# One decoder layer on eight cores: a place of its own for tile 0's second-norm rows, and other points for loads and weight casts

### What does this kernel compute?

```python
def hybrid_layer(h, ...):
    u = rms_norm(h, norm_mix_g)
    z_pool, z_q, z_k, z_v, z_gp, z_ga = split(u @ w_in)
    pooled = multiscale_pool(z_pool)
    mixed = einsum("blgc,gcd->blgd", pooled, pool_w)
    y_pool = (mixed * pool_scale) @ w_pool_br
    y_attn = sliding_window_attention(q, k, v, sinks, rel_bias) @ w_attn_br
    merged = sigmoid(z_gp) * y_pool + sigmoid(z_ga) * y_attn
    h = h + merged @ w_out
    u2 = rms_norm(h, norm_mlp_g)
    return h + square(relu(u2 @ w_up)) @ w_down    # then a final rms_norm
```

### What was edited?

The second-norm rows of tile 0 get a buffer of four rows (`ub0`, at SBUF offset 0, where the q weights were), so that no row waits for a store; their four stores go out behind the gate load of tile 2. The pooled sums of tile 1 are loaded ahead of the residual rows of tile 0, which now all wait for the end of tile 0's attention. The cast of the output weights (`ot`) waits for those pooled sums. The MLP casts sit at other points, one for each of tiles 2 to 5, at the first head pair, and up2 behind. The quarters dn1, dn2 and dn3 are cast straight into SBUF at the end of the attention stage, where they were loaded from DRAM before.

```diff
@@ -200,7 +200,7 @@
     out_d = nc.dram_tensor("out", [TOK, D], F32, kind="ExternalOutput").ap()
     q_s, ga_s, gp_s, pooled_s = ([nc.dram_tensor(f"s_{n}{t}", [128, 8, TT], BF16).ap() for t in range(nt)]
                                  for n in ("q", "ga", "gp", "pooled"))
-    mlp_s = {n: nc.dram_tensor("s_" + n, [128, 8192], BF16).ap() for n in ("up3", "dn0", "dn1", "dn2", "dn3")}
+    mlp_s = {n: nc.dram_tensor("s_" + n, [128, 8192], BF16).ap() for n in ("up3", "dn0")}
     scratch = {"q": q_s, "ga": ga_s, "gp": gp_s}
     h2_s = nc.dram_tensor("s_h2", [TOK, D], F32).ap().rearrange("(n p) d -> n p d", p=128)
     u2_s = nc.dram_tensor("s_u2", [TT, D], BF16).ap().rearrange("(n p) d -> n p d", p=128)
@@ -261,6 +261,7 @@
     g2 = S("g2", [128, D], F32, 188 * KB)
     ub2 = S("ub2", [128, 4, D], BF16, 192 * KB)
     pooled = S("pooled", [128, 8, TT], BF16, 196 * KB)
+    ub0 = S("ub0", [128, 4, D], BF16, 0)
     tabM = S("tabM", [128, 2, 512], BF16, 204 * KB)
 
     wup = S("wup", [128, 4, 8, 1024], BF16, 0)
@@ -328,13 +329,12 @@
         names = ["mm", "zeroed", "ident", "ssum", "var", "rsq", "u_row", "consts", "pwT", "pws", "masked", "mmasked", "summed", "presum",
                  "recip", "tsum", "tables", "pooled", "pooled_out", "pooled_in", "ga_in", "merged", "relued", "ssum2", "var2",
                  "rsq2", "u2_row", "tstg", "fss", "fvar", "frs", "final", "g1", "g2", "gfin", "wkv", "wot",
-                 "halo_z", "halo_c", "adds", "xh0", "xh1"]
+                 "halo_z", "halo_c", "u2_out", "adds", "xh0", "xh1"]
         names += sorted({s for s in led.n if s != "mm"})
         sems = {n: st.enter_context(nc.semaphore(n)) for n in names}
         wpool_in = [st.enter_context(nc.semaphore(f"wpool_in{i}")) for i in range(4)]
         x_in = [st.enter_context(nc.semaphore(f"x_in{i}")) for i in range(4)]
         h2_out = [st.enter_context(nc.semaphore(f"h2_out{i}")) for i in range(4)]
-        u2_out = [st.enter_context(nc.semaphore(f"u2_out{i}")) for i in range(2)]
         y_out = [st.enter_context(nc.semaphore(f"y_out{i}")) for i in range(4)]
         turned = [[st.enter_context(nc.semaphore(f"turned{i}_{b}")) for b in range(4)] for i in range(2)]
         turned2 = [st.enter_context(nc.semaphore(f"turned2_{b}")) for b in range(4)]
@@ -487,13 +487,11 @@
             load_q(1)
             load_gp(1)
             sp.wait_ge(sems["pws"], 8)
-            for b in (0, 1, 3, 2):
-                if b == 3:
-                    sp.wait_ge(*ev("mm", "fa", 1, 7))
-                elif b == 2:
-                    sp.wait_ge(*ev("out", "pv", 0, 7))
+            load_pooled(1)
+            sp.wait_ge(*ev("mm", "fa", 1, 7))
+            sp.wait_ge(*ev("out", "pv", 0, 7))
+            for b in range(TB):
                 x_rows(0, b)
-            load_pooled(1)
             sp.dma_start(out=g2[:], in_=gmlp_d.partition_broadcast(128)[:, 0, :]).then_inc(sems["g2"], 16)
             load_ga(1)
             for t in range(1, nt):
@@ -501,8 +499,7 @@
                     load_q(t + 1)
                 else:
                     sp.wait_ge(*ev("mm", "qk", nt - 2, 7, 1))
-                    for i in range(2):
-                        sp.wait_ge(u2_out[i], 32)
+                    sp.wait_ge(sems["u2_out"], 64)
                     for b in range(TB):
                         sp.dma_start(out=u2T[:, :, b * 128:(b + 1) * 128], in_=u2_s[b], transpose=True).then_inc(turned2[b], 16)
                 if t + 1 < nt:
@@ -517,11 +514,13 @@
                 for b in range(TB):
                     if t == 1:
                         sp.wait_ge(sems["u2_row"], b + 1)
-                        sp.dma_start(out=u2_s[b], in_=ub2[:, b % 2, :]).then_inc(u2_out[b % 2], 16)
                     sp.wait_ge(h2_out[b], 16 * t)
                     x_rows(t, b)
                 if t + 1 < nt:
                     load_ga(t + 1)
+                if t == 1:
+                    for b in range(TB):
+                        sp.dma_start(out=u2_s[b], in_=ub0[:, b, :]).then_inc(sems["u2_out"], 16)
             for b in range(TB):
                 store_h2(nt - 1, b)
             for t in range(nt):
@@ -767,17 +766,13 @@
 
                 if t == 0:
                     act.wait_ge(*ev("out", "ot", 0, b, 1))
-                    if b >= 2:
-                        act.wait_ge(sems["ssum2"], b - 1)
-                    else:
-                        act.wait_ge(sems["pooled"], 8 * nt)
-                    out = ub2[:, b % 2, :]
+                    if b == 0:
+                        act.wait_ge(*ev("mm", "q", nt - 1, 7))
+                    out = ub0[:, b, :]
                 else:
                     act.wait_ge(x_in[b], 16 * x_loads("norm2", t))
                     if t > 1:
                         act.wait_ge(turned2[b], 16 * t)
-                    elif b < 2:
-                        act.wait_ge(u2_out[b], 32)
                     elif b == 2:
                         act.wait_ge(*ev("mm", "yp", nt - 1, 7))
                     out = ub2[:, b, :]
@@ -934,9 +929,7 @@
                     dve.wait_ge(sems["rsq2"], t + 1)
                     if t == 0:
                         dve.wait_ge(sems["g2"], 16)
-                if t == 0 and b >= 2:
-                    dve.wait_ge(u2_out[b % 2], 16)
-                out = ub2[:, b % 2, :] if t == 0 else ub2[:, b, :]
+                out = (ub2 if t else ub0)[:, b, :]
                 dve.scalar_tensor_tensor(out=out, in0=xs[:, b, :], scalar=stat[:, 2, b:b + 1], in1=g2[:],
                                          op0=ALU.mult, op1=ALU.mult).then_inc(sems["u2_row"], 1)
 
@@ -1250,17 +1243,18 @@
             for h in range(2):
                 pool.wait_ge(*ev("mm", "fa", h, 7))
                 cast_half(f"ab{h}", wab[:, :, h * 512:(h + 1) * 512], wab_in[h])
+            pool.wait_ge(sems["pooled_in"], 32)
             for h in range(2):
                 cast_half(f"ot{h}", wot[:, :, h * 512:(h + 1) * 512], sems["wot"])
             rsqrt2(0)
-            for name, key in (("up3", ("pv", 1, 7)), ("dn0", ("pv", 2, 5)), ("dn3", ("pv", 3, 3)), ("up1", ("pv", 4, 0)),
-                              ("dn2", ("pv", 4, 6)), ("dn1", ("pv", 5, 3)), ("up0", ("pv", 6, 0))):
+            pool.wait_ge(sems["u2_out"], 64)
+            for name, key in (("up0", ("pv", 2, 0)), ("up3", ("pv", 3, 0)), ("up1", ("pv", 4, 0)), ("dn0", ("pv", 5, 0))):
                 pool.wait_ge(*ev("mm", *key))
                 if name in ("up0", "up1"):
                     cast_mlp(name, wup[:, int(name[2])])
                 else:
                     pool.dma_start(out=mlp_s[name], in_=mlp_d[name]).then_inc(cast[name], 16)
-            pool.wait_ge(*ev("mm", "pv", nt - 2, 7))
+            pool.wait_ge(*ev("mm", "pv", nt - 1, 0))
             cast_mlp("up2", wup[:, 2, 0:6], slice(0, 6))
             pool.wait_ge(*ev("mm", "de", nt - 1, 7))
             cast_mlp("up2", wup[:, 2, 6:8], slice(6, 8))
@@ -1270,11 +1264,11 @@
                 pool.wait_ge(x_in[b], 16 * x_loads("res", nt - 1))
             load_mlp("up3", wup[:, 3])
             load_mlp("dn0", wdn[:, 0])
-            load_mlp("dn3", wdn[:, 3])
+            cast_mlp("dn3", wdn[:, 3])
             pool.wait_ge(*ev("mm", "ya", nt - 1, 7))
-            load_mlp("dn2", wdn[:, 2])
+            cast_mlp("dn2", wdn[:, 2])
             pool.wait_ge(*ev("mm", "ot", nt - 1, TB - 1, 1))
-            load_mlp("dn1", wdn[:, 1])
+            cast_mlp("dn1", wdn[:, 1])
             for t in range(nt):
                 for c in range(32):
                     n = 32 * t + c
```

### Where does the old version spend its time?

One profiled execution on the slowest core, in us unless ns is written; L12 is line 12 of the kernel. 1 busy time (PEld: TensorE's weight loads), 2 busy tenths in 40 slices (PEclk: granted clock), 3 DMA queues, 4 the chain that ended last, 5 costly groups with the idle time before them and its releaser, 6 DMA issues.

```text
span 1966.4 us, 27225 instructions; the slowest of 8 cores (1946.5 to 1966.4 us)
## 1 busy us (share of the span) xinstructions
PE 1876.6 (95%) x9040; PEld 831.1 (42%) x9040; DVE 649.7 (33%) x1066; ACT 659.4 (34%) x1043; POOL 530.4 (27%) x615
## 2 busy tenths in 40 slices
PE   5999999999898699999999999999999999999998
PEld 3544444444333233333334444444444444444443
DVE  3122211111556487768875011121212011121202
ACT  5333444334443354434541404032231404032220
POOL 3434334432310000000001605243251605243240
PEclk9999999999999899999999999999999999999999
DMA  9935423353486667966667422222221122222201
GB/s 221 182 113 151 140 100 116 108 151 128 97 173 167 135 151 176 237 146 186 185 172 223 174 65 86 65 86 65 86 61 45 50 61 86 65 86 65 86 1 43
DMA packets 115926, 232.52 MB, mean 118 GB/s; under 512 B 64528, under 2 KB 76944, under 8 KB 108944
## 3 DMA queue, kind: packets, MB, share of 16 engines
q1 hardware_dynamic: 100608, 187.20, 30.0%
q0 software_dynamic: 14896, 42.99, 13.4%
q10 hardware_dynamic: 288, 0.59, 0.1%
HBM read 180.43 MB, written 78.64 MB: 132 GB/s over the span
## 4 chain that ended last, share of the span: by engine, by line
PE 88%; DMA 5%; DVE 3%; issue 2%; ACT 1%; SPq 0%; POOL 0%; DVEq 0%; POOLq 0%; ACTq 0%
PE ps L574 61%; PE ps L744 22%; DMA gp<-s_gp 2%; PE ps L701 1%; PE ps L672 1%; DMA s_u<-ub 1%; DMA pooled<-s_pooled 1%; PE ps L714 1%; PE ps L697 1%; DMA s_q<-stage 1%; DVE PTs L951 1%; ACT PT L845 1%; DVE ao L1110 0%; DVE PTs L963 0%; PE ps L683 0%
## 5 line engine op out<-in xcount | busy, mean ns | idle before, releaser
L574 PE MATMUL ps<-u2T,wup 128*128 128x512 bf16 x2048 | 443.5, 379 | 0.0
L744 PE MATMUL ps<-wdn,arena 128*128 128x512 bf16 x2048 | 443.3, 379 | 0.0
L1284 POOL TENSOR_TENSOR arena<-relu 128x512 bf16<-128x512 f32 x256 | 281.5, 1103 | 144.1 <-ACT relu L789 143.4
L574 PEld LDWEIGHTS ps<-u2T,wup 128*128 128x128 bf16 x2048 | 200.4, 98 | 241.6
L744 PEld LDWEIGHTS ps<-wdn,arena 128*128 128x128 bf16 x2048 | 200.4, 98 | 241.6
L789 ACT ACTIVATE relu<-ps 128x512 f32<-128x512 f32 x256 | 152.4, 596 | 277.3 <-PE ps L574 256.1
L845 ACT ACTIVATE PT<-ps 128x1024 bf16<-128x1024 f32 x128 | 123.8, 1019 | 186.5 <-PE ps L672 186.5
L789 ACT ACTIVATE stage<-ps 128x512 bf16<-128x512 f32 x192 | 114.4, 597 | 196.3 <-PE ps L574 194.9
L905 ACT ACTIVATE junk<-xs 128x1024 bf16<-128x1024 f32 x32 | 33.8, 1057 | 416.4 <-DVE xs L1153 416.4
L1153 DVE TENSOR_TENSOR xs<-xs,ps 128x512 f32<-128x512 f32 x64 | 43.9, 686 | 386.1 <-PE ps L744 385.8
L574 PE MATMUL ps<-pooled,wpb 128*128 128x512 bf16 x512 | 127.3, 396 | 23.9 <-DVE ga L1027 17.0
(11 more groups left out here) (104 smaller groups left out, 1561.1 us busy)
## 6 DMA issues: line engine op xcount, KB each, us to landing
xs<-x_own SPq DMA_DIRECT2D x64, 512.0 KB, 8.5
xs<-s_h SPq DMA_DIRECT2D x60, 512.0 KB, 5.0
s_h<-xs SPq DMA_DIRECT2D x32, 512.0 KB, 8.6
out<-xs SPq DMA_DIRECT2D x32, 512.0 KB, 2.6
s_q<-stage SPq DMA_DIRECT2D x16, 512.0 KB, 2.7
s_pooled<-pooled_st SPq DMA_DIRECT2D x8, 1024.0 KB, 5.2
s_ga<-stage SPq DMA_DIRECT2D x16, 512.0 KB, 2.8
s_gp<-stage SPq DMA_DIRECT2D x16, 512.0 KB, 2.9
```

What stands on the lines that cost most here:

```text
L574: mm = pe.matmul(o, lhsT=lhs(kc), rhs=rhs(kc), start=(kc == 0), stop=(kc == nk - 1))
L744: mm = pe.matmul(bank(("dn", t, b, hf)), lhsT=arena[:, j * 8 + kc, b * 128:(b + 1) * 128], rhs=wdn[:, j, kc, hf * 512:(hf + 1) * 512], sta ...
L1284: pool.tensor_tensor(out=arena[:, c, :], in0=relu[:, n % 2, :], in1=relu[:, n % 2, :], op=ALU.mult).then_inc(sems["relued"], 1)
```

### How long did it take before?

| what | value |
|---|---|
| median of 3 runs | 1967.48 us (1966.25 to 1967.65) |
| profiled execution | 1967.92 us |
| its span, slowest core (core 0) | 1966.4 us |
| spans of the eight cores | 1946.5 to 1966.4 us |
| TensorE (PE) busy | 1876.6 us, 95% of the span |
| VectorE / ScalarE / GpSimd busy | 649.7 / 659.4 / 530.4 us |
| DMA from 1050 to 1100 us | 16 engines busy 0.92 of the time, 316 GB/s |
| DMA from 1100 to 1150 us | busy 0.34, 93 GB/s |
| PE busy, each 50 us from 1050 to 1350 | 50.00 us |
| landing, float32 cast into SBUF (wup, 2048 KB as written) | median 15.1 us |
| landing, float32 cast into DRAM (s_dn, 2048 KB as written) | median 21.6 us |

### What did the forecast say?

TensorE was taken to bound the kernel. The store's 19.4 us plus 17.8 us for pooled sums and gp loads, with some clock, gave about 37 us, to about 1930; 4 us left for a gp load made 1934 us, range 1924 to 1950.

### Faster or slower?

New time over old: 0.9902, so faster.

The changed kernel takes 1948.86 us (median), beside 1967.57 us before in the same measurement: a ratio of 0.9902, 95% interval 0.9887 to 0.9916, so faster by 18.7 us. The forecast gain was about 33 us.

A forecast was written before the change was run, and what follows sets the result against it.

The forecast's parts named there:

- The store of the second-norm rows: Attention, tile 1: third second-norm row waits for the first's store; four buffers remove this, 19.4 us with slower clock.
- The pooled sums and the gp loads: Attention, 600 to 900 us: PE stops behind tile 1's late pooled sums and slowed gp loads; 17.8 us and some clock.
- 4 us left for a gp load that the long stop had hidden: Attention: allowance of 4 us for a gp load that shows once the long stop no longer hides it.
- The weights should not hurt: MLP: casts straight into SBUF land in 15.1 us, DMA is busy 0.34 after 1100 us, down quarters are wanted late.
- The strongest way to the other side: MLP start: three float32 quarters crowd the queue, weights come late, PE stops some 45 us; about 1975 us (slower: 0.05).

### Why the prediction came close and missed half

The time of 1948.86 us lies inside the forecast range of 1924 to 1950, 1.1 us from its upper end, and 15 us above the forecast 1934. That it lies inside is luck: no term of the sum stood for what cost these 15 us. The main cause of the outcome: the change takes 39.4 us out of the attention stage of the slowest core and puts 20.1 us into the stretch from the last output group of attention to the end, at the start of the MLP. There three float32 weight casts, issued ahead of the residual rows, keep the DMA engines so full that a row load takes 41.95 us and TensorE stops for 17.5 us. With the same casts issued behind the rows the kernel took 1930.57 us and this stretch its old 927.9 us.

- **The store of the second-norm rows, forecast at 19.4 us with the slower clock: right.** The four-row buffer alone took the kernel from 1966.13 to 1951.66 us; the step from tile 1 to tile 2 went from 78.8 to 60.4 us. The time fell by 14.5 us, less than the step, since the core that is slowest then comes to that step 3.1 us later; why is not shown.
- **The pooled sums and the gp loads, forecast at 17.8 us and some clock: right.** The pooled wait is gone, the waits on the line of the gp loads are 2.1 us, and all steps between tiles from tile 2 on are 59.0 to 59.4 us. Together with the buffer the forecast was about 37 us to be had in attention; 39.4 were measured.
- **4 us left for a gp load that the long stop had hidden: not needed here.** In the changed kernel no such wait shows; with the buffer alone, the gp load that follows the removed stop held nobody up either. Without these 4 us the sum was about 1930 us, which is what the kernel takes with the casts behind the rows.
- **"The weights should not hurt": this is the step that failed.** It put the start of the MLP at no cost, and it cost 20.1 us. It asked only whether the weights would come in time, and they did: no down group waited for its quarter. It did not ask what else uses the DMA engines then. It also took the 15.1 us that a cast into SBUF had needed during attention; three of them beside the last loads needed 45.7 us (median). And DMA being busy only 0.34 after 1100 us said nothing of the 50 us before, when it was busy 0.92. The rows of the next tile's second norm are stored and loaded just there, and ScalarE takes them in its strict order between relus, so one late row stops up groups that need nothing of it: ScalarE stood 28.8 us at the first row.
- **The strongest way to the other side had the right place and the wrong victim.** It named crowding by float32 quarters, but of the weights, at 45 us and with a small chance. The crowding came, hit the rows and cost 20.1 us: 17.5 of stop and about 2.6 of slow clock. The granted clock was 0.50, the lower of its two levels, from the end of the stop at 1088.6 to 1092 us, and 1.00 again from 1094 us. So it ate half of the gain without reversing it. With the casts in place put alone into the kernel before, it did reverse: 1975.73 us, 9.6 us slower.

That the casts and not the other moved points make the stop is shown from both sides: with the three quarters cast into DRAM earlier and loaded from there, all else as changed, the kernel took 1934.41 us without any wait for relu; with the casts in place alone in the old kernel, TensorE stopped for 14.2 us.

### What carries over to other kernels?

A background load is judged not only by whether it arrives in time itself, but by which small transfer on the critical path is issued while it is under way: look for the loads that an in-order engine will take next, and issue the bulk behind them. Removing a round trip through DRAM can move its bytes from a stage with slack into the 50 us in which DMA is already 0.92 busy. When time is won in one stage, check the length of the next stage from a fixed event: from the last output group of attention to the end it was 948.0 against 927.9 us, which showed at once where the gain had gone.

### What did the runs show of the hardware that was not expected?

A cast from float32 into SBUF keeps the DMA engines longer for each byte it writes than a bfloat16 load: with 864 packets and 11.01 MB in both, the software queue took 58.1% of the 16 engines over 100 us with three casts and 37.8% with three loads, about 20 us of all engines for three quarters of 2048 KB. Where the casts had this queue to themselves, from 1040 to 1090 us, 6.00 MB as written took 78.8% of 50 us: by an estimate from these figures 6.6 us of all engines for each MB, 1.9 times the 3.4 us of the loads, near the ratio of the bytes that the two read.

In these runs a small load was the slower the more bulk was still outstanding when it was issued. The first of the residual rows (512 KB, another queue) landed in at most 8.2 us where the casts were issued behind it, in 22.6 us where the same quarters were loaded as bfloat16 ahead of it (19.8 us in the kernel before), and in 41.95 us behind the three casts.
